# Where the low-rank products of the running sequences are accumulated: one ring of banks or two

### What does this kernel compute?

```python
z = rmsnorm(x, norm_g) @ w_in
zs = z_sh + rwkv_mu * (z_prev - z_sh)          # r, k, v, zw, za are columns of zs
w = -softplus(-(w_decay0 + tanh(zw) @ w_decay_up)) - 0.5     # zw: 64 columns
decay = exp(-exp(w))
a = sigmoid(w_iclr0 + za @ w_iclr_up)                        # za: 64 columns
kk = normalise(k * k_k);  k = k * (1 + (a - 1) * k_a)
# per token: S = S diag(decay) + (S (-kk)) (kk a)^T + v k^T ;  y = S r
y_r = (groupnorm(y) + bonus) * silu(z_rg) @ w_out_rwkv
y_g = rg_lru(conv(z_lx)) * silu(z_lg) @ w_out_lru
out = x + (sigmoid(m_r) * y_r + sigmoid(m_g) * y_g) @ w_out
```

### What was edited?

In pass 3 the low-rank step takes two banks of `m` once, in place of two banks of `m` twice, and two banks of `p` besides. TensorE makes the two products of 512 columns first, into the banks of `m`, and then the two of 16 columns, into those of `p`; ScalarE empties them in that order. The waits for the former step's readers stand ahead of the wait for the first product. In the other passes the order of the work of this step stays.

```diff
--- before.py
+++ after.py
@@ -238,7 +238,8 @@
             op(st, "A", 1.0 if samp else 0.69, (of("z", g, 3), "P"), done, (of("b2", back=1), "A"))
             op(st, "D", 1.1 + 0.4 * samp + 0.45 * (full and g == 2), (st, "A"), *([(of("tk", 1, back=2), "P")] if g == 2 else []))
         st = of("lora")
-        op(st, "P", 0.8 if samp else 0.6, (("zl", p), "A"), banks=[("m", 2, 1 + samp, [(st, "A")])])
+        op(st, "P", 0.8 if samp else 0.6, (("zl", p), "A"), banks=[("m", 2, 1, [(st, "A")])] + (
+            [("p", 2, 1, [(st, "A")])] if samp else []))
         op(st, "A", 2.0 if samp else 1.4, (st, "P"), done, (of("b2", back=1), "A"))
         op(of("kk"), "A", 0.74, (of("sh", 1), "D"), done, (of("b2", back=1), "A"))
         pe(of("kks"), 1.9, "D", 0.8, (of("kk"), "A"), ring="m", n=1 + samp)
@@ -953,13 +954,15 @@
                 if n == 0:
                     pe.wait_ge(s("ld_lw"), 16)
                     pe.wait_ge(s("ld_lw2"), 16)
-                m = 0
-                for r in ROWS:
-                    for c in [cols(p)] + ([slice(2 * PT, 2 * PT + NS)] if SAMP[p] else []):
-                        pe.wait_ge(*room(st, m))
-                        pe.matmul(ps(st, m)[:, 0:c.stop - c.start], lhsT=lora_w[r, hp * 128:(hp + 1) * 128],
-                                  rhs=LW[r, c], start=True, stop=True).then_inc(fill(st, m), 1)
-                        m += 1
+                for m, r in enumerate(ROWS):
+                    pe.wait_ge(*room(st, m))
+                    pe.matmul(ps(st, m)[:, 0:PT], lhsT=lora_w[r, hp * 128:(hp + 1) * 128], rhs=LW[r, cols(p)], start=True,
+                              stop=True).then_inc(fill(st, m), 1)
+                if SAMP[p]:
+                    for m, r in enumerate(ROWS):
+                        pe.wait_ge(*room(st, 2 + m))
+                        pe.matmul(ps(st, 2 + m)[:, 0:NS], lhsT=lora_w[r, hp * 128:(hp + 1) * 128],
+                                  rhs=LW[r, 2 * PT:2 * PT + NS], start=True, stop=True).then_inc(fill(st, 2 + m), 1)
             elif k == "kks":
                 pe.wait_ge(s("sq"), n + 1)
                 head_sums(st, p, T2, onesblk)
@@ -1235,17 +1238,19 @@
                 act.copy(out=LW[64:128, c], in_=T1[64:128, 0:ncol]).then_inc(s("lwt"), 1)
             elif k == "lora":
                 hp = st[2]
-                i = 0
-                for dst, off in ((CL, WD0), (AI, WI0)):
-                    for c in parts(p):
-                        act.wait_ge(*filled(st, i))
-                        if i == 0 and n:
-                            act.wait_ge(s("b2d"), n)
-                            if samp and hp:
-                                act.wait_ge(s("smp"), hp)
-                        act.activation(out=dst[:, c], in_=ps(st, i)[:, 0:c.stop - c.start], func=AF.Sigmoid,
-                                       bias=pv(off, hp)).then_inc(empty(st, i), 1)
-                        i += 1
+                if n:
+                    act.wait_ge(s("b2d"), n)
+                    if samp and hp:
+                        act.wait_ge(s("smp"), hp)
+                for i, (dst, off) in enumerate(((CL, WD0), (AI, WI0))):
+                    act.wait_ge(*filled(st, i))
+                    act.activation(out=dst[:, 0:PT], in_=ps(st, i)[:, 0:PT], func=AF.Sigmoid, bias=pv(off, hp)).then_inc(
+                        empty(st, i), 1)
+                if samp:
+                    for i, (dst, off) in enumerate(((CL, WD0), (AI, WI0))):
+                        act.wait_ge(*filled(st, 2 + i))
+                        act.activation(out=dst[:, PT:NCOL], in_=ps(st, 2 + i)[:, 0:NS], func=AF.Sigmoid,
+                                       bias=pv(off, hp)).then_inc(empty(st, 2 + i), 1)
             elif k == "kk":
                 hp = st[2]
                 act.wait_ge(s("shd"), num("sh", p, hp, 1) + 1)
```

### What did one profiled run look like?

The page is one execution under the profiler, slowest core; times in us unless marked ns, Lnnn a source line. Parts: engine busy times, 40 slices in busy tenths (PEclk is TensorE's granted clock), DMA queues, the critical chain, the costliest instruction groups (busy, mean ns, idle before and its releaser), DMA issues.

```text
span 2115.5 us, 60812 instructions; the slowest of 8 cores (2096.9 to 2115.5 us)
## 1 busy us (share of the span) xinstructions
PE 1745.7 (83%) x22959; PEld 937.3 (44%) x22959; DVE 1210.4 (57%) x2516; ACT 1059.7 (50%) x1978; POOL 168.9 (8%) x213
## 2 busy tenths in 40 slices
PE   2686778788788888888787888888776999999998
PEld 1353445445444544444444444444432444444443
DVE  2365776577667668767676858586753212212243
ACT  3677667866675665555556565565452011111122
POOL 1000000000000001011010102020102111100000
PEclk9797999899899999999999999999787999999999
DMA  9213110311021120403122122213023565644343
GB/s 199 70 32 101 32 20 15 94 33 18 17 44 30 22 42 12 72 12 60 24 42 42 32 42 42 42 16 68 12 41 60 99 102 95 100 85 72 96 148 114
DMA packets 65860, 121.49 MB, mean 57 GB/s; under 512 B 39973, under 2 KB 40206, under 8 KB 62302
## 3 DMA queue, kind: packets, MB, share of 16 engines
q0 software_dynamic: 24512, 72.91, 21.1%
q1 hardware_dynamic: 41070, 44.70, 7.0%
HBM read 177.10 MB, written 13.47 MB: 90 GB/s over the span
## 4 chain that ended last, share of the span: by engine, by line
PE 50%; DVE 17%; ACT 16%; issue 14%; DMA 3%; DVEq 1%; ACTq 0%; POOL 0%; SPq 0%; POOLq 0%
PE pb L937 14%; PE pb L1140 11%; PE pb L1173 6%; PE pb L1151 5%; ACT L1397 2%; PE pb L1018 2%; DMA s_ARENA<-xprev 2%; PE pb L874 1%; DVE s_ARENA L1746 1%; PE pb L867 1%; PE pb L998 1%; DVE s_ARENA L1774 1%; ACT s_ARENA L1203 1%; PE pb L1037 1%; DVE s_ARENA L1636 1%
## 5 line engine op out<-in xcount | busy, mean ns | idle before, releaser
L937 PE MATMUL pb<-s_hTB,s_WB 128*128 128x512 bf16 x1536 | 411.5, 400 | 1.1 <-issue 0.9
L1140 PE MATMUL pb<-s_hTB,s_WB 128*128 128x512 bf16 x1024 | 227.5, 380 | 5.7 <-DVEq L1487 5.7
L937 PE MATMUL pb<-s_HA,s_WB 128*128 128x512 bf16 x768 | 210.3, 405 | 2.1 <-DVE s_shc L1542 1.9
L1802 DVE TENSOR_TENSOR s_ARENA<-pb,s_ARENA 128x512 f32<-128x512 f32 (+1 forms) x96 | 48.3, 517 | 274.7 <-PE pb L1151 274.7
L1424 ACT ACTIVATE s_ARENA<-pb 128x512 f32<-128x512 f32 (+1 forms) x96 | 40.6, 458 | 304.1 <-PE pb L1140 304.1
L937 PEld LDWEIGHTS pb<-s_hTB,s_WB 128*128 128x128 bf16 x1536 | 128.9, 101 | 138.5 <-issue 22.6
L1636 DVE CAST s_ARENA<-pb 128x512 bf16<-128x512 f32 x160 | 109.8, 686 | 122.3 <-PE pb L1037 121.6
L673 POOL DMA_DIRECT2D s_WB<-w_in x106 | 56.7, 536 | 1425.3 <-PE pb L867 796.7
L1140 PEld LDWEIGHTS pb<-s_hTB,s_WB 128*128 128x128 bf16 x1024 | 99.1, 98 | 120.6 <-issue 7.7
L1299 ACT CAST s_ARENA<-pb 128x512 bf16<-128x512 f32 x192 | 110.1, 583 | 76.9 <-PE pb L1019 76.4
L1018 PE MATMUL pb<-s_ARENA 64*64 64x128 bf16 x1536 | 107.7, 235 | 43.2 <-ACT s_ARENA L1299 13.8
(11 more groups left out here) (253 smaller groups left out, 3525.4 us busy)
## 6 DMA issues: line engine op xcount, KB each, us to landing
s_WB<-w_in POOLq DMA_DIRECT2D x106, 512.0 KB, 5.1
s_ARENA<-xprev SPq DMA_DIRECT2D x8, 1024.0 KB, 11.3
s_ARENA<-xown SPq DMA_DIRECT2D x8, 1024.0 KB, 5.3
s_hTB<-xown SPq DMA_DIRECT2D x8, 1024.0 KB, 5.3
yp<-s_hTB SPq DMA_DIRECT2D x16, 512.0 KB, 3.4
s_ARENA<-wout POOLq DMA_DIRECT2D x11, 512.0 KB, 6.0
s_ARENA<-swkv SPq DMA_DIRECT2D x8, 512.0 KB, 4.4
o_wkvs<-s_ARENA SPq DMA_DIRECT2D x8, 512.0 KB, 7.2
```

Of the source, the lines that this page charges most:

```text
L937: i = pe.matmul(ps(key)[:, 0:PT], lhsT=wt[:, kc, :], rhs=HT[p // 2][:, kc, cols(p)], start=(kc == 0), stop=(kc == 15))
L1140: i = pe.matmul(ps(st, h)[:, 0:PT], lhsT=wt[:, kc, :], rhs=hTB[:, kc, cols(h)], start=(kc == 0), stop=(kc == 15))
```

### How fast was the old version?

| | us |
|---|---|
| median of 3 runs | 2116.09 |
| the runs | 2110.34, 2116.09, 2117.74 |
| the profiled execution, its own time | 2116.85 |
| its span on the slowest core | 2115.5 |
| spans of the eight cores | 2096.9 to 2115.5 |
| TensorE busy (matmul) | 1745.7 |
| VectorE busy | 1210.4 |
| ScalarE busy | 1059.7 |

### What did the forecast say?

It took TensorE's in-order wait for ScalarE to empty a bank (44.4 us in 8 stalls) as the cost, expected 1.8 us back a step, 8 times, so 2116 - 14 = 2102 us, with a range of 2082 to 2122.

### Did it help?

Run time went down by 1.4%.

The changed kernel takes 2084.55 us (median; the kernel before, on the same chip, 2114.38). The ratio is 0.9857, with a 95% interval of 0.9838 to 0.9877: 29.8 us less, or 3.7 us for each of the 8 steps with the running sequences. The profiled execution took 2083.99 us, its span on the slowest core is 2083.0 us. Some executions of any of these kernels run at a lower clock on part of the cores and take longer; the medians are over all executions and the ratios over the others alone, against the kernel before on the same chip, so that a ratio is not the quotient of two medians of this document.

What follows compares the result with a forecast made beforehand.

Steps and rivals of the forecast that it cites:

- the stall would go and ScalarE would come no earlier: Low-rank step with running sequences: TensorE's 44.4 us in 8 stalls vanish, but ScalarE's first eviction starts where it did.
- The step that failed: Work TensorE does ahead behind the low-rank products: 3.3 us a step at hand, 1.8 us taken, 14 us over 8.
- ScalarE's lag: Low-rank step: ScalarE finishes RG-LRU exponentials and loads the sigmoid's table before its first eviction; TensorE waits 5.55 us each.
- a second pair that is ready earlier: Low-rank step: ScalarE finds all four products ready, sparing about 0.59 us and a handoff, some 0.8 us a step.
- the halving: 3.3 us a step cut to 1.8, since chunk products wait for ScalarE themselves (34.5 us in 29 stalls).
- The way to slower: Chunk products left one bank through ScalarE's lag, replanned order worse: 1.5 us lost a step, 2128 us; slower by over 0.3%: 0.18.

### Why was the prediction right in its direction and too small?

The cause of the 29.8 us is that TensorE no longer stands idle while ScalarE is late. Before, the third of the four low-rank products needed the bank of the first; TensorE takes its steps in the order of its program, so every step behind it waited too, 44.4 us in 8 stalls. With the wait put back into the changed kernel, and with it the former sequence of the four products, but with the new step order and banks, it took 2117.54 us (ratio to before 1.0011); with the old order kept and the second use of the banks taken away by leaving out the two small products, it took 2078.05 us (0.9836).

- That the stall would go and ScalarE would come no earlier was right. None of the 44.4 us is left under its name, and in the step that was looked at ScalarE began its first eviction 6.2 us after TensorE's first low-rank product, as before.
- The step that failed is the size of the work that TensorE can do under ScalarE's lag. The prediction took 0.8 us for a second pair that is ready earlier, a chunk product of 0.64 us and one quarter of a projection, 1.82 us: 3.3 us a step, 26 us in all, and halved that to 1.8 us a step, 14 us. It measured 3.7 us a step, 29.8 us, more than even the 3.3. What it left out is the rest of the queue: the trace after shows four quarters under the lag, 16 matmuls in 3.8 us (1.04 + 2.76), beside the chunk products, and the trace before already had three of them between the stall and the head sums, the next step to need those banks. A kernel in which TensorE could go ahead by one quarter only, and then had to wait for ScalarE, gained 17.8 us (0.9916). So of the 15.8 us that the forecast lacked, about 12 lie in the quarters beyond the first.
- The other 4 us lie in the halving. It was put down to part of the wait moving to the chunk products' wait for ScalarE. That wait stayed, 33.4 us over the whole run where it was 34.5, but part of the old wait did move: between the first and the last of the eight steps TensorE's idle time outside it rose from 92.8 to 114.6 us, so half of the 44.4 us came back, 6.1 us of it at the head sums, which use the same banks next, and 8.6 us at another line of the chunk products (10.0 us, and 1.4 with the stall put back into the changed kernel); the rest is spread over other lines. The discount was right in kind and too large for a sum that already stopped at one quarter: with one quarter of work ahead the gain was 17.8 us, where the prediction had 26 before the halving and 14 behind it.
- The range, 2082 to 2122 us, held the time only 2.6 us above its lower end, by its width. The way to slower, that two of the chunk products' three banks are held through ScalarE's lag and that the new order falls worse, didn't come: with the new order and the extra banks, and the stall put back, the time was that of before. The kernel with neither, which left out the two small products, lay 0.2% under the changed one, with intervals that overlap.
- The fallen clock was not in the prediction, though the trace of the kernel before shows it: a quarter took 1.82 us behind the stall, and 1.04 us in the same place after the change. It looks like a second gain, and it is not. With the stall put back but filled with repeated products in seven of the eight steps, so that TensorE stayed at full clock there, the kernel took 2112.60 us (ratio to before 1.0012, interval 0.9983 to 1.0041; 1.0011 with the plain stall). In the step that was looked at TensorE was 2.0 us earlier at the head sums than with the plain stall, and then waited 1.43 and 0.91 us for ScalarE and VectorE, so that 0.2 us were left at the next projections. Had the 2.0 us stayed, seven steps would make 14 us or 0.66%, which the interval excludes.

Why a product of 16 columns can't lie beside one of 512 in the same bank: the Trainium skill (PSUM — Partial Sum Buffer, The four PSUM rules) says that a matmul's output lies in one bank, which holds 512 FP32 values. The products of 512 columns fill theirs, as the shapes of 128x512 f32 in the profile agree; no run here tries a product of 16 columns in the same bank.

### What carries over to other kernels?

When an engine that works in order waits for a bank, the price is the work standing behind it that needs nothing from the late engine: count that work in its queue up to the next true dependence, and not only the first step. Of a wait that is taken away part turns up elsewhere, here half of the 44.4 us; look which of the next steps use the same banks or the late engine's results, and take that part off once, from the whole wait. And to hold the clock behind a stall is a gain only where TensorE is what the next steps wait for; fill the stall with useless work to tell the two apart.

### What did the hardware show that was not expected?

- In the fifth of the eight steps, in three kernels: with a wait of TensorE filled by 28 repeats of a low-rank product (6.20 us, then 0.30 us idle), the granted clock stayed at 1.00, 2.4 GHz, behind the wait. With 20 repeats (4.47 us, then 2.03 us idle) it was 0.60 and 0.55 for 4 us behind it. With the 6.8 us of the wait left idle it was 0.50, 1.2 GHz, in the 4 us behind it and 0.81 in the next 4.
- At the lower clock for some 5 us behind a wait, the kernel lost nothing that can be measured: with all eight waits idle the ratio to before was 1.0011, with seven of them filled 1.0012. In the step that was looked at, TensorE waited 1.43 and 0.91 us for other engines behind the filled wait, and 0.21 and 0.23 us behind the idle one.
